# Stick-breaking attention: the score masks are added in PSUM by VectorE instead of by identity matmuls on TensorE

## The edit

The identity matmuls on the masked tiles go; each score matmul closes its own accumulation. VectorE adds the mask tile to the score bank in place, one instruction for each masked tile, and tells ScalarE by a new semaphore; ScalarE's `EZ` waits for that in masked steps and for the score matmul in the others. In VectorE's program `mask(t + 1)` stands ahead of `Am(t - 1)`. The wait for the loading of the masks moves from TensorE to VectorE.

```diff
+    def masked(t):
+        return [c for c, (s, kb) in enumerate(pair_of(t)) if msb_idx(s, kb) is not None]
+
+    nmk = [0]
+    for t in range(NT):
+        nmk.append(nmk[-1] + (1 if masked(t) else 0))
+    s_zm = sem("z_masked")
...
             for c, (s, kb) in enumerate(pair_of(t)):
-                mi = msb_idx(s, kb)
-                r = mm(PS(c, 0, CH), kT[h % 2][:, kb * 128:(kb + 1) * 128], qT[h % 2][:, s, 0:CH], start=True, stop=(mi is None))
-                if mi is not None:
-                    r = mm(PS(c, 0, CH), cbf[:, IDB, :], msk[:, mi, 0:CH], start=False, stop=True)
+                r = mm(PS(c, 0, CH), kT[h % 2][:, kb * 128:(kb + 1) * 128], qT[h % 2][:, s, 0:CH], start=True, stop=True)
             r.then_inc(s_z, 1)
...
-        pe.wait_ge(s_msk, 16)
...
             if t < NT:
-                act.wait_ge(s_z, t + 1)
+                if masked(t):
+                    act.wait_ge(s_zm, nmk[t + 1])
+                else:
+                    act.wait_ge(s_z, t + 1)
...
+        def mask(t):
+            if t >= NT or not masked(t):
+                return
+            dve.wait_ge(s_z, t + 1)
+            for c in masked(t):
+                s, kb = pair_of(t)[c]
+                r = dve.tensor_tensor(PS(c, 0, CH), PS(c, 0, CH), msk[:, msb_idx(s, kb), 0:CH], ALU.add)
+            r.then_inc(s_zm, 1)
+
+        dve.wait_ge(s_msk, 16)
+        mask(0)
         for t in range(NT + 3):
...
             i = t - 1
+            mask(t + 1)
             if 0 <= i < NT:
                 dve.wait_ge(s_ec, i + 1)
```

## The computation

```python
def stick_breaking_attention(q, k, v):          # 8 heads x 128, bf16 products, f32 sums
    for q0 in range(0, S, Q_BLOCK):
        z = einsum('bqhd,bkhd->bhqk', q[:, q0:q_end], k[:, :q_end]) * scale
        mask = s[None, :] < t[:, None]
        log_1m = where(mask, -softplus(z), 0.0)
        after = cumsum(log_1m, axis=3, reverse=True) - log_1m
        a = where(mask, exp(log_sigmoid(z) + after), 0.0)
        outs.append(einsum('bhqk,bkhd->bqhd', a, v[:, :q_end]))
```

## The kernel as it stood

| what | us |
|---|---|
| time, median of 3 runs (lowest to highest) | 2038.9 (2029.13 to 2080.31) |
| the profiled execution: its own time | 2023.28 |
| the profiled execution: span of the slowest core | 2022.2 |
| stick-breaking stage, first to last score matmul | 240.4 to 656.6 |

### Profiler output for the unedited kernel

One profiled execution on the slowest core, in us unless ns is written; L12 is line 12 of the kernel. 1 busy time (PEld: TensorE's weight loads), 2 busy tenths in 40 slices (PEclk: granted clock), 3 DMA queues, 4 the chain that ended last, 5 costly groups with the idle time before them and its releaser, 6 DMA issues.

```text
span 2022.2 us, 36567 instructions; the slowest of 8 cores (2017.1 to 2022.2 us)
## 1 busy us (share of the span) xinstructions
PE 1853.9 (92%) x13776; PEld 1323.2 (65%) x13776; DVE 793.4 (39%) x1118; ACT 770.0 (38%) x1252; POOL 96.4 (5%) x185
## 2 busy tenths in 40 slices
PE   1678999999998888989989999999999998999994
PEld 0335777777775666674448888888888885444442
DVE  3565144444446333324564444444444442001032
ACT  2444366666678445553663222222222221101010
POOL 0000000000000000000000000000000001000000
PEclk9889999999999999999999999999999999999997
DMA  9333211112102830004334443434434355744445
GB/s 207 118 99 67 42 22 31 34 22 43 22 2 44 139 56 8 8 1 147 126 118 99 77 82 66 84 69 79 79 68 85 66 103 113 117 75 82 74 132 180
DMA packets 41769, 155.96 MB, mean 77 GB/s; under 512 B 4600, under 2 KB 6008, under 8 KB 39160
## 3 DMA queue, kind: packets, MB, share of 16 engines
q0 software_dynamic: 28048, 97.00, 28.2%
q1 hardware_dynamic: 13552, 56.63, 8.8%
HBM read 233.83 MB, written 16.78 MB: 124 GB/s over the span
## 4 chain that ended last, share of the span: by engine, by line
PE 80%; DMA 7%; DVE 4%; ACT 4%; issue 3%; SPq 0%; DVEq 0%; ACTq 0%; POOLq 0%
PE psA L1369 15%; PE psB L1369 15%; PE psA L1484 6%; PE psB L1484 6%; PE psB L713 5%; PE psB L718 4%; DMA xa<-x_p 3%; DMA out<-xo 2%; PE psB L715 2%; PE psA L1166 2%; PE psA L1168 2%; PE psA L790 2%; PE psA L771 2%; PE psB L800 2%; PE psA L367 1%
## 5 line engine op out<-in xcount | busy, mean ns | idle before, releaser
L1369 PE MATMUL psA<-h2T,wu 128*128 128x258 bf16 x2752 | 309.7, 273 | 0.7 <-DVE Y L1404 0.7
L1369 PE MATMUL psB<-h2T,wu 128*128 128x258 bf16 x2752 | 309.7, 273 | 0.0
L1369 PEld LDWEIGHTS psA<-h2T,wu 128*128 128x128 bf16 x2752 | 268.8, 98 | 34.8 <-issue 1.0
L1369 PEld LDWEIGHTS psB<-h2T,wu 128*128 128x128 bf16 x2752 | 268.9, 98 | 33.8
L880 DVE TENSOR_TENSOR Am<-EZ,EC 128x516 bf16<-128x516 f32 x160 | 111.4, 696 | 208.3 <-ACT EC L844 208.1
L1380 ACT ACTIVATE A<-psB,gp_s 128x1032 f32<-128x1032 f32 x44 | 53.4, 1213 | 252.7 <-PE psB L1369 250.4
L1047 ACT ACTIVATE Pm<-psA 128x516 bf16<-128x516 f32 x160 | 95.6, 597 | 106.7 <-PE psA L1008 68.2
L1380 ACT ACTIVATE A<-psA,gp_s 128x1032 f32<-128x1032 f32 x44 | 53.3, 1211 | 212.0 <-PE psA L1369 209.8
L844 ACT ACTIVATE EC<-psA 128x516 f32<-128x516 f32 x160 | 95.8, 599 | 89.2 <-PE psA L790 89.1
L1396 DVE SCALAR_TENSOR_TENSOR A<-psB,gp_s,A 128x1024 f32<-128x1024 f32 x44 | 56.5, 1284 | 185.2 <-ACT A L1380 185.2
L1484 PE MATMUL psA<-wdp,G 128*128 128x512 bf16 x528 | 121.7, 385 | 5.9 <-DVEq L165 5.9
(11 more groups left out here) (241 smaller groups left out, 2814.1 us busy)
## 6 DMA issues: line engine op xcount, KB each, us to landing
wu<-wup_p POOLq DMA_DIRECT2D x88, 512.0 KB, 7.7
wdp<-wdn_p POOLq DMA_DIRECT2D x44, 512.0 KB, 5.3
xa<-x_p SPq DMA_DIRECT2D x32, 512.0 KB, 10.0
wo<-w_o POOLq DMA_DIRECT2D x4, 2048.0 KB, 17.8
xr<-x_own SPq DMA_DIRECT2D x8, 1024.0 KB, 8.7
x1s<-yv SPq DMA_DIRECT2D x8, 1024.0 KB, 5.6
xo<-x1s SPq DMA_DIRECT2D x16, 512.0 KB, 4.8
out<-xo SPq DMA_DIRECT2D x16, 512.0 KB, 5.6
```

What stands on the lines that cost most here:

```text
L1369: r = mm(PS(4 * hh + s, 0, CH), wu[i][hh][:, k, :], h2T[:, k, s, 0:CH], start=(k == 0), stop=(k == 15))
```

## Expected

TensorE was taken to bound the first six heads of the stick-breaking stage. Terms of +9, -2, +4 and +3 us summed to 14 us slower (0.7%); expected 2052 us, range 2028 to 2076.

## Measured

Change in run time: +1.8%.

| | us |
|---|---|
| time after, median of five executions (lowest 2064.08) | 2064.64 |
| the kernel before, median of the runs taken beside it | 2029.13 |
| ratio, 95% interval | 1.0185 (1.0161 to 1.0208) |
| profiled execution after: its own time, span of the slowest core | 2066.58, 2065.5 |
| stick-breaking stage after, first to last score matmul, slowest core | 245.4 to 700.1 |

A forecast was written before the change was run, and what follows sets the result against it.

The forecast's parts named there:

- The main cause: Stick-breaking stage: Am(t-1), 0.70 us, stands behind mask(t+1) on VectorE while weigh(t-1) waits for it on TensorE.
- a step with two masks and full projection work: First six heads: stalls 0.3 to 0.5 us, saves 0.22 of identity matmuls, taken as +0.25 us a step.
- The mask's 0.43 us, 0.77 for a pair: VectorE: a mask instruction was forecast at about 0.42 us, two of them at about 0.75 us.
- the path scores, masks, weights, value matmul: Masked step: 0.25 us results and semaphores, 0.75 mask, 0.70 Am, 0.1 semaphore, about 1.8 us from score issue to weigh.
- all two-mask steps: First six heads: 36 two-mask steps, each at +0.25 us, together +9 us.
- one-mask steps at -0.05 us: First six heads: 42 steps, each stalling about as much as its 0.11 us saving, together -2 us.
- The 0.86 us of projection work: TensorE's filler between scores and weigh: 0.86 us projection plus 0.44 cumulative sums, about 1.3 to 1.5 us.
- the last two heads: Seventh head, with less filler, about +4 us; the last, where VectorE is busy 32 of 44 us, about +3.
- the six heads: First six heads, bounded by TensorE: two-mask steps +9 us, one-mask steps -2 us.
- the saving: 152 identity matmuls at 0.11 us of TensorE each: 16.7 us at most, about 12.5 in the first six heads.

## Review

### Why the prediction was right in direction and too small in size

The forecast was slower by 14 us, within 2%; measured were about 37 us, 1.85%. The time of 2064.6 us lies in the range of 2028 to 2076, but that is owed to the width of the range: the loss is over two and a half times the forecast one.

**The main cause** is the one forecast: VectorE works its instructions off in program order, and the masks, which wait for the scores of the coming step, stand ahead of the attention weights that TensorE needs to weigh the values in that same step. TensorE's idle time ahead of the value matmuls rose from 2.3 us, all for copies of finished outputs, to 37.6 us (23.9 for the weights, 13.7 for such copies). Instructions that do nothing useful, put at the same place in the otherwise unchanged kernel, slow it by 3.1% with the same two waits, though the exponential of the scores waits for nothing new. Holding that exponential back by 0.76 us in two-mask steps, with VectorE untouched, costs 0.35%. And putting the weights ahead of the masks gives back 23 of the 37 us, all of it in the first six heads, which then take 332.5 us in sum, as before the change (332.3), where they took 354.5.

**Right: a step with two masks and full projection work.** Forecast +0.25 us (0.3 to 0.5 lost, 0.22 of matmuls saved); measured 0.25 or 0.26 in four of the six two-mask steps of the third head. The mask's 0.43 us, 0.77 for a pair, and the path scores, masks, weights, value matmul were read rightly from neighbours of the same shape.

**Wrong: this step was taken for all two-mask steps.** In the third step of a head VectorE also copies the finished outputs of the head before. They stand behind masks, weights and the copy of a finished projection, 2.6 us of work in a row, and the value matmul needs the bank that they empty: +1.15 us in each head from the second to the sixth. The forecast counted only what stands between the mask and the weights, not what the delay pushes behind them. With the copies of finished outputs taken one step earlier this step lost 0.45 us, and the kernel's time fell by 9.3 us, to 2055.4.

**Wrong: one-mask steps at -0.05 us.** The seven one-mask steps of a head were forecast to lose about as much as the 0.11 us that each saves. In the last of them, which is the last step of the head, no projections are placed; nothing covers even one mask there, and it costs +0.94 us. It is not the order alone: with the weights ahead of the masks this step still costs 0.41 us, and with the exponential alone held back 0.38. The other six cost 0.8 us in sum, and 0.45 of that goes when copies of finished outputs are taken earlier. The 0.86 us of projection work read from one step was used for all, where the schedule has none in the last.

**Mis-sized: the last two heads.** Forecast were about 4 and 3 us; measured 7.3 and 8.6 (42.5 to 49.8 and 41.3 to 49.9 us). Their masked steps lose 0.3 to 0.9 us each; the seventh head has fewer projections to fill, and the first five steps of the last have none. Neither order helps: with the weights ahead of the masks these heads are as slow (49.8 and 49.4 us), and the chain then runs weights, mask, exponential of the scores, exponential of the sums, weights. VectorE is in the loop either way; the exponential of the scores held back alone costs these heads 1.6 and 1.8 us. In the last head TensorE's clock fell too, and by the estimate of the last section about 3 of its 8.6 us may be the clock's.

In sum the six heads were forecast at +7 us and measured at +22.2, the last two at +7 and +15.9.

**Right, and paid away: the saving.** About 12.5 us were forecast for the identity matmuls in the first six heads. Without any masks the stage is 11.7 us shorter than before the change, 10.7 of it in those heads, so the saving was there. The new waits ate it first: the stage lost 38.4 us net, thus some 50 us against what it could be without masks.

What stays open: of the 16 us that separate the times of the kernel without masks and the one before, some 4 lie outside the stage (1.9 between the two profiled executions, which are 13.6 apart) and were not followed up.

### What to carry to other kernels

Work moved to a half-idle engine is not priced by its duration but by its place in that engine's program: ask what the new instruction waits for, and list everything behind it up to the next point where a busy engine waits. Then go through the schedule step by step and find the steps with the least work to cover it, for a mean step hides them: here the step with the copies and the step without filler cost 2.1 us of a head's 3.9. An engine that is idle because it waits is not free; an instruction that makes it wait for something later takes all that stands behind it along.

### What the runs showed of the hardware that was not expected

TensorE's granted clock, 1.00 through the last head on all eight cores before the change, fell in that head on all eight after it. The windows from 646 us on of the slowest core after (stretch, its us, then TensorE's busy us and count, the same for weight loads, VectorE, ScalarE and GpSimd, then the granted clock, DMA share and GB/s):

```profile
646.00:652.00 6.00, 3.65 (x26) 2.02 (x26) 3.66 (x9) 4.37 (x9) 3.18 (x6) 1.00 0.29 92
652.00:658.00 6.00, 3.70 (x17) 1.42 (x15) 3.92 (x10) 4.13 (x9) 0.00 (x0) 0.62 1.04 202
658.00:664.00 6.00, 4.89 (x29) 2.41 (x29) 3.72 (x10) 4.58 (x9) 0.00 (x0) 0.50 0.37 64
...
670.00:676.00 6.00, 5.35 (x33) 2.90 (x35) 5.28 (x9) 4.59 (x9) 0.00 (x0) 1.00 0.01 1
```

After a stretch in which TensorE was busy 3.65 of 6 us, with waits for the weights, the clock went to 0.50, the lower of its two levels (1.2 GHz), and by 670 us it was back at 1.00. The page "TensorE: Matmul & The Clock Gate" of the Trainium skill, in "Part 1: The HAM clock gate", says that the gate sets the clock by how busy TensorE has been recently; these rows agree. Over the eight cores the last head took 47.9 us at a mean clock of 0.93, 49.2 and 49.3 at 0.90, 49.4 to 50.1 at 0.85 and 0.86 (49.9 on this core) and 50.8 at 0.83. A straight line through these, an estimate, gives 46.6 us at 1.00: about 3 of the 8.6 us would then be the clock's, and the rest the waits'. No run separates the two.

A pair of value matmuls that follows a wait takes 0.14 us of issue and 0.38 us in the chain of the two-mask step shown above (366.34 and 366.48). A pair in the flow, in a step without masks of the same chain, takes 0.22:

```profile
383.10 0.22 PE psB L806 x2
```

So each of these waits costs TensorE about 0.3 us more than the stretch in which VectorE is still at work. The 0.14 us are already in TensorE's idle time, the other 0.16 are not. That closes the sum in an estimate: with the masks TensorE idles 35.1 us more ahead of the value matmuls than without any (37.6 against 2.5, the latter for copies), in 69 more waits (73 against 4); 35.1 and 69 times 0.16 make 46 of the 50 us by which the two stages differ.
